# First convolution weights issued behind the last expert's weights instead of between the returned rows

### What does this kernel compute?

```python
for layer in range(DEPTH):
    if layer % 2 == 0:
        ...                                    # attention + recurrence
    else:
        mix_p, cp = short_conv(rmsnorm(hp, norm_mix[layer]), w_in_c[l], conv_w[l], w_out_c[l], zeros_prev)
        ...
    hp = hp + mix_p
    hs = hs + mix_s
    hp = hp + hier_moe(rmsnorm(hp, norm_ffn[layer]), ...)
    hs = hs + hier_moe(rmsnorm(hs, norm_ffn[layer]), ...)

def short_conv(xn, w_in, conv_w, w_out, prev):
    z = xn @ w_in
    bg, cg, h = jnp.split(z, 3, axis=-1)
    u = cg * h
    ...                                        # conv: three taps over u
    y = (bg * conv) @ w_out
```

### What was edited?

The three transfers of the first convolution block are issued after those of the last expert and of `gmix`, ahead of the wait for the last expert's weights and of all returned rows. The second block is issued behind chunk 4 as before; nothing stands between chunks 2 and 3 any more.

```diff
                 if l == 0:
                     sp.wait_ge(g_mm, 2 * PAIRS)
                     sp.dma_start(gmix[:], norm_mix[1:2, :].partition_broadcast(P)).then_inc(gmix_in, 16)
+                    sp.wait_ge(y_mm, 27)
+                    conv_load(0, 0)
                     sp.wait_ge(w2_in[SLOTS[0][(NE - 1) % 6]], 16 * fetched(0, NE - 1))
...
                         sp.dma_start(yab[c][0:ROWS[c], i, :], both[first:first + ROWS[c], :]).then_inc(rows_in[c], 16)
-                    if l == 0 and c in (2, 4):
-                        s = c // 2 - 1
-                        sp.wait_ge(y_mm, 27 + s)
-                        conv_load(s, s)
+                    if l == 0 and c == 4:
+                        sp.wait_ge(y_mm, 28)
+                        conv_load(1, 1)
```

### What does the profiler show before the change?

The page is one execution under the profiler, slowest core; times in us unless marked ns, Lnnn a source line. Parts: engine busy times, 40 slices in busy tenths (PEclk is TensorE's granted clock), DMA queues, the critical chain, the costliest instruction groups (busy, mean ns, idle before and its releaser), DMA issues. The chain is left out here.

```text
span 1144.5 us, 20493 instructions
## 1 busy us (share of the span) xinstructions
PE 1027.3 (90%) x8711; PEld 797.7 (70%) x8711; DVE 411.5 (36%) x905; ACT 311.9 (27%) x723; POOL 191.3 (17%) x190
## 2 busy tenths in 40 slices
PE   6999999999999899878868699999998999787785
PEld 5999988965898665444434499999997655444441
DVE  5243465247337411011103856555447211011016
ACT  6245345247215112111102521222232212111110
POOL 7344313120000222222110000000001122221210
PEclk9999999979899999999889889999999999998998
DMA  7422122420646899999998724243677999999996
GB/s 227 98 85 99 46 66 72 114 94 2 207 154 265 352 415 416 415 417 416 417 417 307 186 56 106 61 111 115 217 147 297 377 415 413 417 416 417 415 385 234
DMA packets 115012, 282.82 MB, mean 247 GB/s; under 512 B 22866, under 2 KB 70014, under 8 KB 98504
## 3 DMA queue, kind: packets, MB, share of 16 engines
q1 hardware_dynamic: 105192, 263.64, 62.1%
q0 software_dynamic: 9728, 17.85, 4.2%
HBM read 270.55 MB, written 27.02 MB: 260 GB/s over the span
## 5 line engine op out<-in xcount | busy, mean ns | idle before, releaser
L994 PE MATMUL banks<-w,xgT 128*64 128x256 f32 x2048 | 256.6, 410 | 60.8 <-DMA w<-in_w_dram 59.6
L994 PEld LDWEIGHTS banks<-w,xgT 128*64 128x64 f32 x2048 | 162.6, 148 | 163.3 <-DMA w<-in_w_dram 65.3
L1815 DVE TENSOR_TENSOR hh<-banks,sg 128x128 f32<-128x128 f32 x64 | 18.7, 292 | 393.5 <-ACT sg L1356 393.5
L605 POOL DMA_INDIRECT y_rows<-ys,yidx x60 | 59.7, 996 | 353.3 <-ACT ys L1371 351.2
L1005 PE MATMUL banks<-w,hT 128*64 128x512 f32 x512 | 116.9, 598 | 0.3
L1089 PE MATMUL banks<-xc_hi,wc_hi 128*128 128x272 f32 x384 | 110.1, 289 | 0.3 <-DVE xc_lo L1438 0.3
L1089 PE MATMUL banks<-xc_lo,wc_hi 128*128 128x272 f32 x384 | 110.0, 289 | 0.0
L1089 PE MATMUL banks<-xc_hi,wc_lo 128*128 128x272 f32 x384 | 109.1, 294 | 0.9 <-DVE wc_lo L1906 0.9
L601 POOL DMA_INDIRECT xr<-x_rows,gidx x32 | 33.6, 1051 | 399.9 <-DVE yidx L1792 389.5
L591 POOL TENSOR_TENSOR wab_lo<-wab,wab_hi 128x512 fp32r<-128x512 f32 x56 | 77.2, 1409 | 126.5 <-ACT wab_hi L1165 125.8
L701 PE MATMUL banks<-wab_hi,xc_hi 128*128 128x256 f32 (+1 forms) x320 | 92.3, 288 | 3.8 <-DVE xp_lo L1438 2.1
(11 more groups left out here) (301 smaller groups left out, 1824.3 us busy)
## 6 DMA issues: line engine op xcount, KB each, us to landing
w<-in_w_dram SPq DMA_DIRECT2D x192, 1024.0 KB, 23.7
wab<-in_w_in_ab_dram SPq DMA_DIRECT2D x13, 1024.0 KB, 5.1
wc<-in_w_in_c_dram SPq DMA_DIRECT2D x24, 512.0 KB, 5.6
yab<-y_rows SPq DMA_DIRECT2D x16, 512.0 KB, 6.8
wo<-in_w_out_ab_dram SPq DMA_DIRECT2D x4, 1024.0 KB, 7.3
x_rows<-XF SPq DMA_DIRECT2D x8, 512.0 KB, 3.1
wo<-in_w_out_c_dram SPq DMA_DIRECT2D x4, 1024.0 KB, 5.8
H<-in_x_prompt_dram SPq DMA_DIRECT2D x4, 512.0 KB, 8.4
```

What stands on the lines that cost most here:

```text
L605: pool.indirect_dma_start(y_dram[l][:, :], bass.IndirectOffsetOnAxis(ap=index.bitcast(U32), axis=0), ys[i][:, :], None, bounds_check=4 * T ...
L994: last = pe.matmul(bank[hb][64 * f:64 * f + 64, 0:2 * P].rearrange("p (w j) -> p w j", w=2), xgT[i][:, k, 64 * ab:64 * ab + 64], w13[s][:, ...
L1815: dve.tensor_tensor(hh[ab][:], bank[3 + ab][:, P:2 * P], sg[ab][:], ALU.mult).then_inc(hh_ok, 1)
```

### What were the times without the change?

| | |
|---|---|
| median of three runs | 1144.61 us (1143.09 to 1145.78) |
| profiled execution | 1146.26 us, span 1144.5 us |
| granted TensorE clock, mean | 0.954 |
| TensorE matmul busy | 1027.3 us (90%) |
| VectorE busy | 411.5 us (36%) |
| ScalarE busy | 311.9 us (27%) |
| HBM read and written | 270.55 MB and 27.02 MB |

### What did the forecast say?

The prediction took VectorE, waiting for the first returned rows, to bound the kernel there. Its sum was 1144.6 + 0.6 (delay of first rows) - 0 (removal between chunks) = 1145.2 us, range 1142.8 to 1148.4 us.

### Did it help?

The edit hardly moved the run time (+0.38%).

The kernel takes 1148.61 us, the median of nine runs (1146.86 to 1150.66), against 1144.61 us for nine runs before: a ratio of 1.0038 with a 95% interval of 1.0026 to 1.005, so about 4.3 us slower (3.0 to 5.7). The forecast was 1145.2 us, no difference; the measured time is 3.4 us above it, and 0.2 us above the range. The profiled execution took 1149.55 us, with a span of 1147.8 us, 3.3 us longer than before.

A forecast was written before the change was run, and what follows sets the result against it.

The forecast's parts named there:

- What bounds the kernel there: Around the change VectorE sets the end; delaying its first returned rows moves the whole convolution by about as much.
- Taking the transfers away from between the rows: Between chunks 2 and 3 the three transfers delay only loads and rows that nothing awaits; removing them gains about 0.
- The transfers thus mostly fill an idle gap: Behind the last expert's weights, 5.0 us of transfers run from about 612 to 617 us, delaying first rows 0.6 us.
- The share of 0.18 in the gap: From 613 to 615 us, before the change, the DMA engines are busy only 0.18 of the time.
- The slower case: Engines finishing the last expert near 615 us make rows or last scatter 3 us later: 1147.6 us; slower ends 0.27.

### Why was the prediction wrong?

**Main cause.** The moved 1.5 MB of convolution weights stand in the one SyncE queue ahead of the first returned rows, and their last packets land too late for these. In the kernel after, the last packet ahead of the moved weights landed at 616.09 us, the last moved packet 4.67 us behind it, at 620.76, and VectorE used the first rows 3.07 us behind that, at 623.83. Counted from the last transfer that both kernels issue alike (`gmix`), the first rows are used 2.82 us later than before (19.22 against 16.40 us). The convolution ends as much later (2.83 us, by the issue of the output weights that waits for its end), and the kernel takes 1148.61 instead of 1144.61 us. A kernel that moved only one third of the weights had no delay of the rows and took 0.9999 of before. One that put all of them directly ahead of the rows used the rows 10.05 us behind the issue of the weights, where rows with nothing ahead of them take 4.92 us from their own issue, and took 1.0061 of before.

**What bounds the kernel there: right, and the exact size by luck.** The prediction said that VectorE's wait for the first rows sets the convolution's start, and that a delay passes through by about as much. In the kernel after, the first rows' 2.82 us of delay were 2.83 us at the convolution's end. Two amounts of 0.39 us cancel in this: VectorE waited 0.49 us for chunk 1's rows instead of 0.88, and eight products of the last expert pair took TensorE 3.16 us instead of 2.77. TensorE had idled 9.21 us ahead of its first transposes instead of 6.94, and its granted clock from 640 to 645 us was 0.65 instead of 0.90, a mean over stretches at the lower level (1.2 GHz) and the upper (2.4 GHz). Elsewhere the delay changed more on its way: 2.34 to 2.65 us in a second trace of the change and 6.27 to 7.32 with all weights directly ahead of the rows (both against the kernel that moved one third), 1.68 to 2.39 with the weights early in 4 KB runs (contiguous pieces of 4 KB instead of 512 B), and 1.06 to 0.15 with two thirds early.

**Taking the transfers away from between the rows is worth about 0: right as far as the trace shows.** Chunk 3, whose rows are now issued right behind those of chunk 2, was added at 647.25 us instead of 645.13, late by the same 2.12 us of span time as the first rows. ScalarE's rounding of the first weights had no idle time before it in either trace of the change.

**"The transfers thus mostly fill an idle gap, and I put 0.6 us of delay on the first rows": the step that failed.** It let the transfers start at about 612 us, run 5.0 us and end near 617.

- The length was about right and the start was wrong. From the last packet ahead to the last moved packet it was 4.67 us, and 4.62 in a second trace; but that packet ahead landed at 616.09 us and not at 612. The share of 0.18 in the gap is a mean over 16 DMA engines; by it about three engines' worth of work was still going on (an estimate, 0.18 x 16). With one, two and three transfers moved, the last moved packet came 1.51, 3.02 and 4.67 us behind the last packet ahead, some 1.5 us for each, as if none of the gap had been used where it mattered. The last four packets ahead each start as the one before ends, as on a single DMA engine. That one engine, or a few, lagged behind the others is an inference, as the records do not name the engine.
- The bytes left do not give the delay. When the rows went out, 1.10 of the 1.57 MB had landed; from 613 to 617 us the DMA engines carried 233 and 160 GB/s at shares of 0.74 and 0.52. With two thirds moved, 0.94 of 1.05 MB had landed, and the rows still took 5.77 us from issue to use instead of 4.65. In both kernels, in a second trace of the change and with all weights directly ahead of the rows, the first rows were used 3.04 to 3.18 us behind the last moved packet. Short runs are not the whole cost: with the same bytes in 4 KB runs the rows still took 6.46 us and were used 1.68 us late.
- A term was missing: the queue's time to issue. Issuing the three transfers behind the last expert's weights held the SyncE queue for 11.50 us, to 616.48 us, and for 13.10 us in a second trace. The rows themselves went out 1.47 us later for it, counted from the common transfer; 1.34 us in the second trace, against the kernel that moved one third. But this did not end last. Rows issued at 617.83 us and taking the 4.65 to 4.92 us of rows with nothing or one third ahead would have been used by 622.75 us (an estimate), and they were used at 623.83. With two thirds moved the rows went out on time, and yet were used at the same distance from the last moved packet. In 4 KB runs the three issues took 1.38 us, the rows went out on time, and they were used 1.14 us earlier than in the kernel after (18.08 against 19.22 us); whether that came from the missing hold or from the longer runs is not shown.

The Trainium skill ("DMA: Bandwidth & Descriptors", section "Two DMAs through the same engine are not ordered") states that within one queue of one DMA engine descriptors start in order, though nothing orders transfers across the 16 engines. The traces agree as far as they show it: where the last moved packet landed 2.7 us or more behind the issue of the rows, the first rows were used 3.04 to 3.18 us behind that packet. Of the Trainium skill's same page, the section "Issuing engines are not separate DMA queues" calls the time to initiate a transfer usually small beside the transfer itself; here it differs, 11.50 us for three whose last packet landed 15.78 us behind the start of their issue.

**The slower case was named and under-rated.** It said that some DMA engines finish the last expert late, near 615 us, so that the moved weights run to about 620 us and the rows land 3 us later, 1147.6 us, with a chance of 0.27 for all slower ends. This is what the trace shows: the last packet ahead at 616.09 us, the last moved one at 620.76, and the first rows 2.82 us later.

**What stays open is part of the size.** The traces show 2.3 to 2.8 us by the first rows, and the times 4.3 us (3.0 to 5.7) and, when measured again, 3.0 us (1.4 to 4.6). Behind the convolution a single trace does not price the delay. Counted from the same transfer, it is 3.06 us at the second mixture's first hidden product, between 0.87 and 3.75 us up to the last but one, 5.96 us at the last, and 4.00 us at the end of the span. The kernel with nothing moved early wanders there too, between -0.37 and 2.44 us and then 4.64 at the last. The jump at the last expert, where VectorE was idle 10.33 us instead of 5.27, stands in that kernel as well (10.29), and not in the second trace of the change (5.31), so it is not shown to come from the change. Nor do the times exclude a share of the removal from between the rows: with both blocks loaded behind all rows the kernel took 1.0021 of before (1.0007 to 1.0036), of which a wait of ScalarE for the first weights, which the change does not have, explains 0.74 us.

### What carries over to other kernels?

A low mean DMA share ahead of a critical transfer does not say how much a prefetch can put there: the share is a mean over engines, and the critical transfer waits for the last packet ahead of it. Before a prefetch is moved ahead in a queue, look up when the last packet ahead of it lands, and add the prefetch's time to that, not to the start of the gap. Move only the part whose last packet still lands in time: here one third of 1.5 MB showed no cost, and all of it did. Ask also how long the issuing queue is held, and whether the next critical issue stands behind that hold.

### What did the runs show of the hardware?

Issuing three 512 KB transfers took the SyncE queue 1.38 us in 4 KB runs and 11.50 to 13.10 us in 512 B runs at the same place, with the last expert's transfers still ahead of them. In 512 B runs one transfer took 0.43 us there, and two took 8.02. With the waits passed first, directly ahead of the rows, three were issued in 2.18 us, so the hold is not a property of the transfers alone.

The mean over the DMA engines hid a tail. Before the change the DMA share was 0.08 from 615 to 617 us, and the last packets ahead of the rows landed one after the other, 0.15 to 0.16 us apart, up to 616.74. Each 512 KB transfer in 512 B runs put behind that tail moved its own last packet by 1.5 to 1.6 us, with one, two or three of them.

512 B runs moved at 306 to 316 GB/s with DMA shares of 1.16 to 1.18, and the rows that followed at 406 GB/s with 1.02, all in one trace.

The last expert's weights arrive with a jitter of their own. TensorE waited for them 0.19 to 0.42 us in four traces and 2.12 to 3.62 us in four others, with the same instructions up to there in two kernels, one of either kind (0.26 and 2.12 us). In the four with the longer wait the 32 products behind it took 5.36 us instead of 3.67. In the second trace of the change TensorE had waited 2.15 us, and the granted clock was 0.69 from 615 to 617 us and 0.50 (the lower level, 1.2 GHz) from 617 to 619.
